# The sampled tokens' state step spread over the prompt's chunks

## The diff under test

The sampled tokens' rows are turned in the first chunk. Each later chunk adds one token's outer product to its state: VectorE masks the row of B for that token, TensorE multiplies, VectorE adds. GpSimd multiplies the old state by its decay in place, one state a chunk. After the loop are left the eighth state, the 16 output matmuls, and the rows of x turned once more for the skip. The mask is put on the row of B (8x256) where it was on the row of x (8x512). The masked rows lie where the values of head 1 go, so the load of those values moves behind the last state.

```diff
+        brw8, bm8 = stretch(39392 - 20960, ("brw8", [P, 2 * NST]), ("bm8", [P, 2 * NST]))
...
-        sx = [mT[0][:, 4 * b:4 * b + 4, :].rearrange("p h l -> p (h l)") for b in range(2)]
+        xd8 = y8[0:NB, :]
...
-                    load_head(sp, n, n)
+                    load_keys(sp, n, n)
+                load_values(sp, 0, 0)
...
+                    if j == 2:
+                        pe.wait_ge(S("decm_rdy"), 3)
+                        pe.wait_ge(S("rows8_rdy"), 2)
+                    elif j > 2:
+                        pe.wait_ge(S("snew_rdy"), j - 2)
...
+            new = slice(SEQ, TOK)
+            def rows_of_samples():
+                pe.wait_ge(S("xr_rdy"), 2)
+                pe.wait_ge(S("brw_rdy"), 2)
+                pe.wait_ge(S("gm_rdy"), 2)
+                for c in range(4):
+                    pe.transpose(pb[0:NB, 0, c * P:(c + 1) * P], xbcT[:, c, new], ident)
+                for c in range(2):
+                    pe.transpose(pb[0:NB, 1, c * P:(c + 1) * P], xbcT[:, 4 + c, new], ident)
+                pe.wait_ge(S("decm_rdy"), 1)
+                pe.matmul(pb[:, 1, 2 * P:2 * P + NB * H], ones[0:NB, :], decm[0:NB, :, :].rearrange("p b h -> p (b h)"), start=True, stop=True).then_inc(S("new_tr"), 1)
+            def add_to_state(b, bank):
+                pe.wait_ge(S("decm_rdy"), b + 4)
+                for g in range(2):
+                    last = pe.matmul(pb[:, bank, g * 256:(g + 1) * 256], bm8[0:NB, g * P:(g + 1) * P], xd8[:, g * 256:(g + 1) * 256], start=True, stop=True)
+                last.then_inc(S("bx_mm"), 1)
+            def sample_rows_out(b):
+                pe.wait_ge(S("snew_rdy"), b + 1)
+                for g in range(2):
+                    last = pe.matmul(pb[0:NB, 5 + g, 0:256], cm[:, g, b, :], shist[:, b * 512 + g * 256:b * 512 + (g + 1) * 256],
+                                     start=b == 0, stop=b == NB - 1)
+                return last
...
+                if j == 0:
+                    rows_of_samples()
+                else:
+                    if j + 1 < PT:
+                        pe.wait_ge(S("xr_rdy"), j + 2)
+                    else:
+                        pe.wait_ge(S("snew_rdy"), NB - 2)
+                    add_to_state(j - 1, 0)
-            new = slice(SEQ, TOK)
-            pe.wait_ge(S("brw_rdy"), PT)
-            pe.wait_ge(S("gm_rdy"), PT)
-            for c in range(4):
-                last = pe.transpose(pb[0:NB, 0, c * P:(c + 1) * P], xbcT[:, c, new], ident)
-            last.then_inc(S("xr_tr"), 1)
-            for c in range(2):
-                last = pe.transpose(pb[0:NB, 1, c * P:(c + 1) * P], xbcT[:, 4 + c, new], ident)
-            last.then_inc(S("b_tr"), 1)
-            pe.wait_ge(S("decm_rdy"), 1)
-            pe.wait_ge(S("yd_used"), PT)
-            pe.matmul(pb[:, 4, 0:NB * H], ones[0:NB, :], decm[0:NB, :, :].rearrange("p b h -> p (b h)"), start=True, stop=True).then_inc(S("sdec_mm"), 1)
-            pe.wait_ge(S("brw_rdy"), TILES)
-            pe.wait_ge(S("qo_rdy"), 3 * PT)
-            for b in range(NB):
-                pe.wait_ge(S("sx_rdy"), b + 1)
-                if b > 1:
-                    pe.wait_ge(S("snew_rdy"), b - 1)
-                for g in range(2):
-                    last = pe.matmul(pb[:, 2 + b % 2, g * 256:(g + 1) * 256], brw[PT % 2][0:NB, g * P:(g + 1) * P],
-                                     sx[b % 2][0:NB, g * 256:(g + 1) * 256], start=True, stop=True)
-                last.then_inc(S("bx_mm"), 1)
-            for g in range(2):
-                for b in range(NB):
-                    pe.wait_ge(S("snew_rdy"), b + 1)
-                    last = pe.matmul(pb[0:NB, 5 + g, 0:256], cm[:, g, b, :], shist[:, b * 512 + g * 256:b * 512 + (g + 1) * 256],
-                                     start=b == 0, stop=b == NB - 1)
-            last.then_inc(S("ys_mm"), 1)
+            for b in range(NB - 2):
+                sample_rows_out(b)
+            add_to_state(NB - 1, 1)
+            pe.wait_ge(S("qo_rdy"), 3 * PT - 1)
+            for c in range(4):
+                last = pe.transpose(pb[0:NB, 2, c * P:(c + 1) * P], xbcT[:, c, new], ident)
+            last.then_inc(S("new_tr"), 1)
+            sample_rows_out(NB - 2)
+            sample_rows_out(NB - 1).then_inc(S("ys_mm"), 1)
...
+            def decayed(b):
+                if b == 0:
+                    pool.wait_ge(S("rows8_rdy"), 2)
+                    pool.wait_ge(S("shist_in"), 16)
+                old = shist[:, b * INNER:(b + 1) * INNER]
+                pool.tensor_tensor(heads(old), heads(old), bc(sdec[:, b * H:(b + 1) * H], 2, [P, H, 64]), ALU.mult).then_inc(S("old_rdy"), 1)
+                decayed(j)
...
+                else:
+                    act.wait_ge(S("new_tr"), 1)
+                    act.wait_ge(S("small_st"), 48)
+                    act.copy(brw8[0:NB, :], pb[0:NB, 1, 0:2 * NST]).then_inc(S("rows8_rdy"), 1)
+                    act.copy(sdec[:, :], pb[:, 1, 2 * P:2 * P + NB * H]).then_inc(S("rows8_rdy"), 1)
-            act.wait_ge(S("xr_tr"), TILES)
-            act.wait_ge(S("xdt_rdy"), PT - 1)
-            act.wait_ge(S("skip_rdy"), PT - 1)
-            act.wait_ge(S("xw_rdy"), PT - 1)
-            act.copy(xrow[PT % 2][0:NB, :], pb[0:NB, 0, :]).then_inc(S("xr_rdy"), 1)
-            act.wait_ge(S("b_tr"), TILES)
-            act.wait_ge(S("st_mm"), PT - 1)
-            act.copy(brw[PT % 2][0:NB, :], pb[0:NB, 1, 0:2 * NST]).then_inc(S("brw_rdy"), 1)
...
+            def sample_masks():
+                dve.wait_ge(S("ew_rdy"), 2)
+                dve.tensor_tensor(decm[0:NB, :, :], bc(ew8[0:NB, :], 1, [NB, NB, H]), bc(ident[0:NB, 0:NB], 2, [NB, NB, H]), ALU.mult).then_inc(S("decm_rdy"), 1)
+                for g in range(2):
+                    last = dve.tensor_tensor(cm[:, g, :, :], bc(xbcT[:, 6 + g, SEQ:TOK], 1, [P, NB, NB]), t_eye, ALU.mult)
+                last.then_inc(S("decm_rdy"), 1)
+            def masked_rows(b):
+                if b == 0:
+                    dve.wait_ge(S("rows8_rdy"), 1)
+                dve.tensor_scalar(bm8[0:NB, :], brw8[0:NB, :], ident[0:NB, b:b + 1], None, ALU.mult).then_inc(S("decm_rdy"), 1)
+            def new_state(b, bank):
+                old = shist[:, b * INNER:(b + 1) * INNER]
+                dve.wait_ge(S("bx_mm"), b + 1)
+                dve.wait_ge(S("old_rdy"), b + 1)
+                dve.tensor_tensor(old, pb[:, bank, :], old, ALU.add).then_inc(S("snew_rdy"), 1)
+                if b + 1 < NB:
+                    masked_rows(b + 1)
...
+                if j:
+                    new_state(j - 1, 0)
...
+                if j == 0:
+                    sample_masks()
+                if j == 0:
+                    dve.wait_ge(S("new_tr"), 1)
+                    dve.wait_ge(S("fill_rdy"), 8)
+                    dve.tensor_tensor(heads(xd8), heads(pb[0:NB, 0, :]), bc(dt[0:NB, PT, :], 2, [NB, H, 64]), ALU.mult).then_inc(S("decm_rdy"), 1)
+                    masked_rows(0)
-            dve.wait_ge(S("ew_rdy"), 2)
-            dve.tensor_tensor(decm[0:NB, :, :], bc(ew8[0:NB, :], 1, [NB, NB, H]), bc(ident[0:NB, 0:NB], 2, [NB, NB, H]), ALU.mult).then_inc(S("decm_rdy"), 1)
-            for g in range(2):
-                last = dve.tensor_tensor(cm[:, g, :, :], bc(xbcT[:, 6 + g, SEQ:TOK], 1, [P, NB, NB]), t_eye, ALU.mult)
-            last.then_inc(S("decm_rdy"), 1)
-            x8, xd8 = xrow[PT % 2][0:NB, :], xdt[PT % 2][0:NB, :]
-            dve.wait_ge(S("xr_rdy"), TILES)
-            dve.wait_ge(S("yd_mm"), PT - 1)
-            dve.tensor_tensor(heads(xd8), heads(x8), bc(dt[0:NB, PT, :], 2, [NB, H, 64]), ALU.mult).then_inc(S("xdt_rdy"), 1)
-            dve.wait_ge(S("xdt_rdy"), TILES)
-            dve.wait_ge(S("sdec_mm"), 1)
-            dve.tensor_copy(sdec[:, :], pb[:, 4, 0:NB * H]).then_inc(S("decm_rdy"), 1)
-            dve.wait_ge(S("decm_rdy"), 3)
-            dve.wait_ge(S("shist_in"), 16)
-            for b in range(2):
-                dve.tensor_scalar(sx[b][0:NB, :], xd8, ident[0:NB, b:b + 1], None, ALU.mult).then_inc(S("sx_rdy"), 1)
-            for b in range(NB):
-                old = shist[:, b * INNER:(b + 1) * INNER]
-                tmp = st1 if b % 2 else xw
-                if b == 0:
-                    dve.wait_ge(S("st_mm"), PT)
-                if b >= 2:
-                    dve.wait_ge(S("snew_rdy"), b - 1)
-                dve.tensor_tensor(heads(tmp[:, :]), heads(old), bc(sdec[:, b * H:(b + 1) * H], 2, [P, H, 64]), ALU.mult).then_inc(S("sd_step"), 1)
-                dve.wait_ge(S("sd_step"), b + 1)
-                dve.wait_ge(S("bx_mm"), b + 1)
-                dve.tensor_tensor(old, pb[:, 2 + b % 2, :], tmp[:, :], ALU.add).then_inc(S("snew_rdy"), 1)
-                if b + 2 < NB:
-                    dve.tensor_scalar(sx[b % 2][0:NB, :], xd8, ident[0:NB, b + 2:b + 3], None, ALU.mult).then_inc(S("sx_rdy"), 1)
+            new_state(NB - 1, 1)
```

(19 more changed lines are left out.)

## The program it belongs to

```python
y, ssm_new = ssd(xs, dt, a, bm, cm, ssm_h0, chunk)      # for a sampled token L = 1:
# new_state[h] = exp(dt[h] * a[h]) * old_state[h] + dt[h] * outer(x[h], b)
# y[h]         = new_state[h] @ c
y = y.astype(h.dtype) + lw['d_skip'][:, None] * xs
y = rmsnorm(y.reshape(Bsz, L, SSM_INNER) * jax.nn.silu(z), lw['norm_ssm_out'])
```

## Where the time went without the edit

| what | value |
|---|---|
| median of 3 runs | 1394.08 us (1390.82 to 1398.53) |
| profiled execution, its span | 1392.65 us, 1390.9 us |
| TensorE busy | 1305.0 us (94%) |
| VectorE busy | 861.6 us (62%) |
| ScalarE busy | 623.0 us (45%) |
| GpSimd busy | 203.7 us (15%) |
| mean granted clock of TensorE | 0.964 |
| HBM traffic over the span | 219 GB/s |

### Its profile

How to read it: one execution, slowest core, us unless ns; L and a number is a source line. 1 busy time by engine, 2 the same in 40 slices (tenths; PEclk the granted TensorE clock), 3 DMA queues, 4 the chain that set the end, 5 groups by cost and what they waited for, 6 DMA issues and landing times.

```text
span 1390.9 us, 22324 instructions
## 1 busy us (share of the span) xinstructions
PE 1305.0 (94%) x8147; PEld 1065.4 (77%) x8147; DVE 861.6 (62%) x1300; ACT 623.0 (45%) x881; POOL 203.7 (15%) x277
## 2 busy tenths in 40 slices
PE   5999999889889998999799996999999999997996
PEld 4887999678757776766688865888888888874885
DVE  4322556378745454545545466988888888855663
ACT  4324224422212222223332226788878778854332
POOL 1110000123112222221010002000000000003541
PEclk9999999999869999999899997999999999998998
DMA  7316110035378999995545437698666999984551
GB/s 261 125 58 150 61 46 34 31 146 168 117 232 305 343 337 330 317 324 207 180 182 201 178 153 279 241 349 303 238 237 232 335 397 398 397 333 149 192 187 61
DMA packets 140926, 306.40 MB, mean 220 GB/s; under 512 B 23441, under 2 KB 57874, under 8 KB 140482
## 3 DMA queue, kind: packets, MB, share of 16 engines
q1 hardware_dynamic: 119730, 229.82, 47.0%
q0 software_dynamic: 14976, 54.53, 10.8%
q10 hardware_dynamic: 6096, 20.45, 4.0%
HBM read 251.27 MB, written 53.49 MB: 219 GB/s over the span
## 4 chain that ended last, share of the span: by engine, by line
PE 46%; DVE 2%; DMA 1%; issue 1%; ACT 1%; POOL 0%; POOLq 0%; ACTq 0%; DVEq 0%
PE pb L2268 6%; PE pb L2270 6%; PE pb L2269 6%; PE pb L2292 3%; PE pb L2294 3%; PE pb L2293 3%; PE pb L1797 3%; PE pb L2584 2%; PE pb L2586 2%; PE pb L2585 2%; PE pb L1799 2%; PE pb L1798 2%; PE pb L2253 1%; PE pb L1821 1%; PE pb L1720 1%
## 5 line engine op out<-in xcount | busy, mean ns | idle before, releaser
L1472 ACT ACTIVATE prob<-pb,nmx 128x1024 f32<-128x1024 f32 (+3 forms) x64 | 47.4, 740 | 168.7 <-DVE nmx L1524 166.7
L2447 DVE TENSOR_TENSOR low_gate<-raw_gate,high_gate 128x2048 fp32r<-128x2048 f32 x44 | 99.2, 2288 | 27.1 <-ACT high_gate L2351 27.1
L2447 DVE TENSOR_TENSOR low_down<-raw_down,high_down 128x2048 fp32r<-128x2048 f32 x44 | 98.9, 2288 | 16.6 <-ACT high_down L2351 16.5
L2447 DVE TENSOR_TENSOR low_up<-raw_up,high_up 128x2048 fp32r<-128x2048 f32 x44 | 98.9, 2287 | 4.7 <-ACT high_up L2351 2.5
L2351 ACT CAST high_gate<-raw_gate 128x2048 fp32r<-128x2048 f32 x44 | 82.2, 1909 | 8.2 <-DMA raw_gate<-in_w_gate 4.7
L516 PE MATMUL pb<-hH,blkH 128*128 128x344 f32 x264 | 84.5, 320 | 0.0
L517 PE MATMUL pb<-hL,blkH 128*128 128x344 f32 x264 | 84.4, 320 | 0.0
L518 PE MATMUL pb<-hH,blkL 128*128 128x344 f32 x264 | 84.3, 319 | 0.0
L1287 POOL DMA_INDIRECT rows<-in_cache_r,pt_at x64 | 60.4, 943 | 159.7 <-PE pb L1398 141.1
L2351 ACT CAST high_up<-raw_up 128x2048 fp32r<-128x2048 f32 x44 | 82.5, 1923 | 2.7 <-SPq L2192 1.8
L2351 ACT CAST high_down<-raw_down 128x2048 fp32r<-128x2048 f32 x44 | 82.0, 1910 | 0.8 <-DMA raw_down<-in_w_down 0.6
(11 more groups left out here) (430 smaller groups left out, 3272.0 us busy)
## 6 DMA issues: line engine op xcount, KB each, us to landing
colsA<-in_cache_t SPq DMA_DIRECT2D x256, 144.0 KB
raw_gate<-in_w_gate SPq DMA_DIRECT2D x32, 1024.0 KB, 9.5
raw_up<-in_w_up SPq DMA_DIRECT2D x32, 1024.0 KB, 10.1
raw_down<-in_w_down SPq DMA_DIRECT2D x32, 1024.0 KB, 8.5
y_d<-yo ACTq DMA_DIRECT2D x22, 512.0 KB, 6.5
y_d<-zero SPq DMA_DIRECT2D x16, 512.0 KB, 4.3
raw<-in_w_blk SPq DMA_DIRECT2D x15, 512.0 KB, 3.4
xt<-in_x_all SPq DMA_DIRECT2D x9, 512.0 KB, 5.9
```

Source lines behind the costliest of these rows:

```text
L2447: dve.tensor_tensor(part(low_[w], c), part(raw[w], c), part(high[w], c).bitcast(F32), ALU.subtract).then_inc(S(w + "_low"), 1)
```

## Expected

The prediction took the sync engine's load chain, 35.2 us from the loop's end to pt_rows, to bound the attention. With the loop 8.5 us longer and slightly less passed on, 1394.1 + 8 = 1402 us, range 1393 to 1408 us.

## Timing with the edit

The kernel now needs 0.67% more time.

The changed kernel took 1405.68 us (median of 5, 1400.61 to 1408.74), the kernel before 1394.08 us (median of 5 beside it). The ratio is 1.0067 with a 95% interval of 1.0037 to 1.0098: slower, by some 9 us by the ratio and by 11.6 us between the two medians. The profiled span went from 1390.9 to 1403.8 us.

A forecast was written before the change was run, and what follows sets the result against it.

The forecast's parts named there:

- the sum: From the loop's end on: loop 8.5 us longer, everything behind it later by that or slightly less, 1394.1 + 8 = 1402 us.
- The other side: Loop and attention start: added work fits gaps, sync chain doesn't hold attention; 11 us saved, 1383 us; chance of faster 0.08.

## Review

### Why the prediction was right, and where its reasons weren't

**The main cause.** The change takes 20 us out of the sampled tokens' step after the chunk loop, and that step isn't what the attention waits for. The attention waits for a chain of loads that the sync engine issues from the loop's end on: page table, two lots of pages, `pt_rows`, then more pages. That chain is as long as before and starts at the loop's end, and the work moved into the loop makes the loop 9.9 us longer. With the moved work left out of the loop, all but the turning of the rows, and the short step kept, the kernel took 1396.1 us beside 1396.4 us of the kernel before (ratio 1.0009, 0.9984 to 1.0034): the saved 20 us are worth nothing that can be measured. With the moved work in it, the loop's last store goes from 366.90 to 376.19 us and the kernel from 1394.1 to 1405.7 us.

**Which of two ends last.** The prediction set a chain of loads of 35.2 us from the loop's end beside a step of 30.0 us, and said that shortening the second does nothing while the first stays. That held: the chain took 34.3 us, the step 9.8 us. VectorE was forecast to be released from its wait for `pt_rows` at about 412 us and was at 412.48, after standing still for 22.13 us where it had stood 2.67 us.

**The loop's length.** The prediction put the loop at 8.5 us longer: up to 8.2 us for seven tokens' products, about 1 us for the turned rows. In the trace it is 9.9 us longer from TensorE's first work in it to its last store, 1.8 us in the first chunk, where the rows are turned, and 8.1 us in the seven others; it began 0.7 us earlier in that execution, so its end came 9.3 us later. The reason given was that TensorE is full in the loop, with at most 1.2 us for the two matmuls of a token. In the changed kernel that fits: TensorE was busy for all of the 60 us from 306 to 366 us, the two matmuls took 1.13 us, and the spacing of the chunks grew by 1.1 us. But it isn't the only chain of that length. With the seven tokens' products left out of the loop and VectorE's and GpSimd's work kept, the spacing stayed at 11.9 us, and TensorE waited 4.1 us for VectorE; with VectorE's and GpSimd's part left out too it was 10.8 us, as before. VectorE's sum and mask, 0.69 and 0.34 us a chunk, add up to nearly the 1.1 us as well. In the run without products a mask took 0.69 us, so how near VectorE comes to holding the loop in the changed kernel isn't settled. Which share is GpSimd's wasn't tried.

**What wasn't in the sum.** The prediction had everything behind the loop move by the same 8.5 us, a little less for what the first blocks have already done. Split at the loop's last store, the traced spans say more. The loop began 0.7 us earlier, took 9.9 us more, and from its last store to the end the changed kernel took 1027.6 us for 1024.0: together the 12.9 us. With half of the page bytes left out from the fourth lot on in both kernels, the loop again took 9.9 us more, but from its last store to the end the changed kernel took 1013.8 us for 1016.1, and no wait for pages was left. So the shortened step gives back some 2 us where the pages don't hold the attention, and with all pages more than that is lost: TensorE's waits for pages grew from 3.9 to 9.6 us, and the matmuls behind such waits ran slower. Between medians the changed kernel is 11.6 us behind with all pages and 4.9 us with half of their bytes (1392.8 and 1388.0 us); by the ratios it is 9.3 and 6.6 us, and with their intervals the pages' share isn't clear of noise in the times.

The first page scores (TensorE's matmuls on a lot of pages) moved by only 5.2 us and the last by 12.7 us. That the first blocks were done while VectorE waited is a part of the 5.2 only: in the trace of the kernel before, the granted clock was 0.66 to 0.72 from 400 to 410 us, and the attention's first eight transposes of probabilities took 1.97 us there for 1.09 us in the changed kernel. With half of the page bytes left out in both kernels, where they took 1.10 us in the kernel before, the first page scores moved by 8.4 us.

The measured 1405.7 us lies within the range of 1393 to 1408 us but above the 1402 us forecast. That it lies no further off is partly luck, since what the sum left out or had too small, the longer waits for pages and 1.4 us of the loop on one side and the 2 us given back on the other, has opposite signs.

**The other side.** The way to 1383 us needed that the loads don't hold the attention. They do, and in more than one place: with `pt_rows` alone loaded ahead of the pages VectorE's wait of 22 us vanished and the kernel took 1412.6 us, with 18.6 us of waits for pages in place of 9.6. With other loads and the stores moved ahead as well it took 1401.8 us, now waiting 9.6 us for the second lot of pages. The same early `pt_rows` in the kernel before changed nothing (ratio 1.0006). So the head start of some 20 us is real but goes from one wait of the same chain into the next.

On pages and gathers together, the Trainium skill ("DMA: Bandwidth & Descriptors", Issuing engines are not separate DMA queues) says that transfers begun by different engines run on the same 16 DMA engines and interleave. The trace fits that: with the stores and other loads moved ahead and half of the later page bytes left out, GpSimd's gathers began at 406.23 us beside a lot of pages issued from 406.00 us, the profile puts the DMA engines' busy share at 1.03 to 1.05 from 415 to 430 us, and TensorE waited 12.56 us for that lot, its only wait for pages. No run moved the gathers alone, so how much of the wait is theirs isn't shown; the lot was also asked for 8.7 us later.

**What stays open.** Why the pages came so much later with `pt_rows` alone moved, which put that kernel 7 us above the changed one in the medians (the intervals of the ratios overlap); what the added work of GpSimd and VectorE costs the loop each by itself; and how fast the changed kernel would be with `pt_rows` and both first lots of pages loaded early.

### What to carry to other kernels

Before a stage is shortened, look for what the next stage waits for besides it: a load that an engine takes in order, issued by a queue that starts only when the stage before ends, can end within 3 us of the visible step, and then hardly any of what is saved on the step is gained. Then work moved into the earlier loop isn't paid for by the shorter step; it delays the load as well. And when one load of such a chain is moved forward, the ones behind it show up next, so the whole order of the queue has to be looked at, with what else uses the DMA engines at that time.

### What the runs showed of the hardware

In all kernels together there were eleven waits for pages of 3.59 us or more. Behind ten of them the next lot's first 64 matmuls took 3.21 to 3.64 us instead of 1.95, and the granted clock fell for them: in the changed kernel it was 1.00 from 484 to 488 us, 0.50 from 493 to 497 us, behind a wait of 3.74 us, and 1.00 again from 500 to 505 us. A clock of 0.50 is the lower of TensorE's two levels, 1.2 GHz for 2.4. Behind a wait of 1.38 us they took 1.96 us. Behind the eleventh, of 3.89 us in the kernel before, they took 1.96 us too, at a granted clock of 1.00, so the length of the wait alone doesn't tell it:

```profile
492.91 3.64 PE L1420 MATMUL pb<-colsA,zq 128*32 128x128 f32 x64 [3.74 <-DMA colsA<-in_cache_t]
```

```profile
545.67 1.96 PE L1378 MATMUL pb<-colsA,zq 128*32 128x128 f32 x64 [3.89 <-DMA colsA<-in_cache_t]
```

In these 64 matmuls alone the lower clock cost up to 1.7 us a wait (3.64 for 1.95).

The decay of one state on GpSimd took 1.04 us in two and 1.69 to 1.70 us in six of eight cases for the same 128x512 operation in the changed kernel. The mask of 8x256 on VectorE took 0.33 to 0.35 us in seven cases and 1.10 us in one. VectorE was at work beside the six long decays. Of the two short ones one ran while VectorE stood idle (from 369.29 us), the other beside the one long mask (from 293.90 us). That the engines hold each other up would fit; it wasn't tried.
